# The second feed-forward part's norm and first two weight slots, moved into the output projection's block

## The chip, the cores and the metric

The kernel runs on one NeuronCore of a Trainium2 chip. Times are device microseconds (us) of one execution. The core has five engines that run side by side and wait for each other by semaphores: TensorE (PE; its weight loads are listed as PEld), VectorE (DVE), ScalarE (ACT), GpSimd (POOL) and SyncE (SP), which issues most DMA loads.

## The reference

512 tokens of width 1024 go through two transformer-like blocks. Of the first block the end matters here:

```python
y = hybrid_mixer(u, ...)                      # ends in z @ w_o
x = x + gt2 * rms_norm(y, g_post_mix[l])
h = rms_norm(x, g_pre_ffn2[l]) * (1 + sc3) + sh3
x = x + 0.5 * gt3 * rms_norm(swiglu(h, w_gate2[l], w_up2[l], w_down2[l]), g_post_ffn2[l])
```

where `swiglu` is `(silu(h @ w_gate) * (h @ w_up)) @ w_down` with 2816 inner columns. The second block's modulation, `silu(c) @ w_ada`, does not depend on the tokens, and the kernel computes it during this feed-forward part. After it come a second mixer (latent attention and retention) and a layer of experts, half of the time.

## The kernel before, in words

All large products are made of three TensorE matmuls. Each fp32 operand is split into a rounded high part (ScalarE, `Copy`) and the rest (VectorE, a subtraction), and `split_products` (L192) adds high x high, high x low and low x high into PSUM. Weights come in slots of 1 MB through a ring of two (`WeightStream`): SP loads the raw slot (L237), ScalarE rounds it (`round`, L243), VectorE subtracts (`rest`, L259), TensorE multiplies.

PSUM has 8 banks of 128 x 512 fp32. Tokens are in 4 tiles of 128. `b.x` is the residual, `b.tok` a token-major scratch, `b.feat` a feature-major scratch (8 chunks of 128 features by 512 tokens), `b.rows` six rows of 1024 broadcast to all partitions.

The order of work around the change is written out by hand; every stage is a `Block` in which each engine has its own program, and at the end of a block all engines meet. `end_of_part` (L184) clears the used semaphores and holds an all-engine barrier on top.

1. `stage_gated_up` makes `z`, and at its end the first of four half slots of `w_o` (`first_slot_products`).
2. `stage_project_split` ("o1") multiplies the other three. The last job's two half slots are taken as tiles 0 and 1 of both, then tile 2 of both, then tile 3 of both, so that tiles finish one after the other. `close_act` and `close_dve` work on finished tiles: copy out of PSUM, root mean square of y (`PostNorm.tok_root`, ScalarE), gate and add to the residual (`add_tok`, L691 to L696, VectorE), root mean square of x (`x_root`, L703, ScalarE), scale (`scale`, L711 and L713, VectorE). SP loads one feed-forward slot early into `b.feat`. At the block's end tile 3 isn't added, and tiles 2 and 3 aren't scaled.
3. `end_of_part`, then `stage_norm_close` (L719 on): rest of the norm, rounding of slot 0, 32 transposes (L783) of `b.tok` into all 8 banks, moves with scale and shift into `b.feat` (L766 VectorE, L746 ScalarE), their high and low parts (L749, L751, L757), 512 tokens wide, and the gate half of slot 0's products.
4. `stage_swiglu`: 22 chunks of 128 inner columns in two parts of 12 and 10, then the down projection of each part. For a chunk TensorE makes 48 matmuls of 512 columns (gate, then up); ScalarE takes silu (L1133) and the high part (L1135), VectorE the product (L1201, "gu") and the low part (L1203). Beside it `LateModulation` multiplies 2 MB of `w_ada` per chunk on VectorE (`add`, L282 and L285: eight steps) and TensorE sums it over partitions (`sums`) ahead of the chunk two later. SP issues the loads in the order late 0, slot 2, late 1, slot 3, late 2, and so on.

In the second mixer the first projection "in2" is followed, without an `end_of_part`, by `stage_turn` and the retention stage.

Of the kernel before, what the change touches and what calls it, by code (L numbers as in the profile page):

```python
# [18 lines left out]
F32 = mybir.dt.float32  # L19
F32R = mybir.dt.float32r  # L20
# [132 lines left out]
class Bufs:  # L153
# [10 lines left out]
    def shared_ring(self, own, name):  # L164

        def far(part, shape, dt):
            return own.enter_context(self.nc.sbuf_tensor(f"{name}_{part}", shape, dt, side="right"))

        return (far("raw", [P, 2, SLOT], F32),
                [far(f"first_{part}", [P, DC, S], F32R) for part in ("hi", "lo")],  # L170
                [far(f"second_{part}", [P, DC, S], F32R) for part in ("hi", "lo")])

# [36 lines left out]
class WeightStream:  # L209


    def __init__(self, nc, b, own, tag, raw, pair=None):
# [6 lines left out]
        self.halves = (0, 1)  # L219
        self.bank = lambda n, i: (n % 2) * TT + i  # L220
# [9 lines left out]

    def load(self, sp, n, j, srcs, first=False):

        if not first:
            sp.wait_ge(self.lo_done, n - 1)
        for at, k, src in srcs:
            w = src.shape[-1]
            sp.dma_start(self.raw[:, j, at:at + k * w].rearrange("p (k n) -> p k n", k=k), src).then_inc(self.arrived[j], 16)  # L237

    def round(self, act, n, j, dmas, width=SLOT, first=False):
# [3 lines left out]
        self.nc.scalar.activation(self.hi[:, j, 0:width], self.raw[:, j, 0:width], ACT.Copy).then_inc(self.hi_done, 1)  # L243
# [13 lines left out]
    def rest(self, dve, n, j, width=SLOT):  # L257
        dve.wait_ge(self.hi_done, n + 1)
        self.nc.vector.tensor_tensor(self.lo[:, j, 0:width], self.raw[:, j, 0:width], self.hi[:, j, 0:width],  # L259
# [296 lines left out]
class LateModulation:  # L556
# [3 lines left out]
    def __init__(self, nc, b, tag, src, skip, silu_at, mod_at, count, scales, gates, row_at):  # L560
# [5 lines left out]
        self.w = [[flat[:, 0:4, :], flat[:, 4:8, :]], [flat[:, 8:12, :], b.feat[:, 4:8, :]]]  # L566
# [89 lines left out]
class PostNorm:  # L656
# [29 lines left out]
    def add_tok(self, dve, i):  # L686

        nc, b, n = self.nc, self.b, i - self.gated_from + 1
        if self.gated_from == 0:
# [4 lines left out]
                                       ALU.mult, ALU.mult).then_inc(self.gated, 1)  # L694
        dve.wait_ge(self.gated, n)
# [18 lines left out]


def stage_norm_close(nc, b, tag, scale_at, shift_at, h_hi, h_lo, post_row, ws, load_second, chunks, tiles=None):

    norm = PostNorm(nc, b, tag, post_row, TT - 1, TT - 2)  # L720
    turned = b.sem(f"{tag}_turned")
    moved_dve = b.sem(f"{tag}_moved_by_vector")
    moved_act = b.sem(f"{tag}_moved_by_scalar")
    hi_done = b.sem(f"{tag}_hi_done")
    lo_done = b.sem(f"{tag}_lo_done")

    def factors(k):
        return b.scale_cols[:, scale_at, k:k + 1], b.mod[:, shift_at * DC + k:shift_at * DC + k + 1]

    with nc.Block() as block:  # L730
        @block.sync
        def _(sp):
            load_second(sp)

        @block.scalar
        def _(act):
            norm.x_root(act, TT - 2)
            ws.round_early(act)
            norm.x_root(act, TT - 1)
            if tiles:  # L740
                ws.round(act, 1, 1, *ws.first, first=True)
            act.wait_ge(ws.lo_done, 1)
            for k in range(0, DC, 2):
                scale, shift = factors(k + 1)
                act.wait_ge(turned, k + 2)
                nc.scalar.activation(b.feat[:, k + 1, :], b.ps[:, k + 1, :], ACT.Identity, bias=shift,  # L746
                                     scale=scale).then_inc(moved_act, 1)
                act.wait_ge(moved_dve, k // 2 + 1)
                nc.scalar.activation(h_hi[:, k, :], b.feat[:, k, :], ACT.Copy).then_inc(hi_done, 1)  # L749
                act.wait_ge(moved_act, k // 2 + 1)  # L750
# [3042 lines left out]
```

## Time and profile before

| | us |
|---|---|
| three runs, median (lowest to highest) | 2878.54 (2877.3 to 2880.98) |
| the profiled execution | 2880.23 |
| its span, first to last instruction | 2878.2 |
| TensorE busy | 2765.5 (96%) |
| VectorE busy | 1998.1 (69%) |
| ScalarE busy | 1093.8 (38%) |
| GpSimd busy | 879.7 (31%) |

The mean granted TensorE clock is 0.986 of full. Busy times of engines overlap, so they don't add to the span; TensorE's ends are modelled, and matmuls overlap by part of their length, so the distance between starts is what one costs. All times below are counted from the start of the span.

### The profile page before, as it was taken

What the parts mean: (1) busy time and instruction counts of PE and PEld (TensorE: products, weight loads), DVE (VectorE), ACT (ScalarE), POOL (GpSimd) and SP (SyncE); (2) the same over time, 40 slices, a digit from 0 to 9 for tenths busy, and PEclk for the clock granted to TensorE, in tenths of its full rate; (3) what the DMA queues carried; (4) which work ended last, traced back from release to release, by engine and by line L of the source; (5) the groups of instructions that cost most, each with busy time, mean ns of one, the idle gap of its engine ahead of it and who ended that gap; (6) DMA issues with size and microseconds to landing.
All of it is one profiled execution on the core that took longest, in us unless ns stands there. A gap on an engine that the chain in (4) does not pass through costs nothing. (4 is left out here: it accounts for less than half of the span.)

```text
span 2878.2 us, 37573 instructions
## 1 busy us (share of the span) xinstructions
PE 2765.5 (96%) x14083; PEld 2330.8 (81%) x14083; DVE 1998.1 (69%) x3500; ACT 1093.8 (38%) x1616; POOL 879.7 (31%) x578
## 2 busy tenths in 40 slices
PE   7999999989998999999988999999999999999998
PEld 6777878865787778878656899999899998998776
DVE  7864354777426863356364599897888998998877
ACT  3222244355424222243253336556333333333333
POOL 0000000023110000000021347677777777775220
PEclk9999999999999999999999999999999999999999
DMA  8954422210424953622011235666998888888994
GB/s 280 296 204 131 115 75 94 66 47 16 113 88 136 296 193 88 132 88 83 3 34 61 104 142 180 209 206 212 367 334 322 325 318 319 315 331 318 351 351 184
DMA packets 306537, 541.69 MB, mean 188 GB/s; under 512 B 19288, under 2 KB 199868, under 8 KB 288700
## 3 DMA queue, kind: packets, MB, share of 16 engines
q1 hardware_dynamic: 212704, 376.67, 38.7%
q0 software_dynamic: 36864, 134.23, 12.7%
q10 hardware_dynamic: 56796, 28.45, 3.5%
q8 instruction: 113, 1.85, 0.3%
q14 instruction: 60, 0.49, 0.0%
HBM read 498.90 MB, written 38.82 MB: 187 GB/s over the span
## 5 line engine op out<-in xcount | busy, mean ns | idle before, releaser
L192 PE MATMUL ps<-part_first_hi,part_second_hi 128*128 128x512 f32 (+3 forms) x1088 | 423.7, 389 | 9.7 <-DVE part_second_lo L1003 3.6
L192 PE MATMUL ps<-part_first_lo,part_second_hi 128*128 128x512 f32 (+3 forms) x1088 | 417.5, 384 | 0.0
L192 PE MATMUL ps<-part_first_hi,part_second_lo 128*128 128x512 f32 (+3 forms) x1088 | 417.2, 383 | 0.0
L192 PE MATMUL ps<-query_h_hi,expert_u_hi 128*128 128x384 f32 (+1 forms) x1152 | 398.2, 346 | 2.3 <-DVE query_h_lo L860 2.2
L192 PE MATMUL ps<-query_h_lo,expert_u_hi 128*128 128x384 f32 (+1 forms) x1152 | 394.0, 342 | 0.0
L2571 POOL TENSOR_TENSOR expert_u_lo<-feat,expert_u_hi 128x1024 fp32r<-128x1024 f32 x142 | 349.5, 2462 | 108.7 <-ACT expert_u_hi L2836 107.4
L192 PE MATMUL ps<-expert_v_hi,expert_w_hi 128*128 128x512 f32 x768 | 303.7, 395 | 8.2 <-DVE expert_w_lo L2742 5.5
L192 PE MATMUL ps<-expert_v_hi,expert_w_lo 128*128 128x512 f32 x768 | 301.5, 393 | 0.0
L192 PE MATMUL ps<-expert_v_lo,expert_w_hi 128*128 128x512 f32 x768 | 301.4, 392 | 0.0
L2747 DVE TENSOR_TENSOR expert_v_lo<-peer_s,expert_v_hi 128x1024 fp32r<-128x1024 f32 x128 | 208.9, 1632 | 116.8 <-ACT expert_v_hi L2844 116.0
L259 DVE TENSOR_TENSOR part_second_lo<-part_raw,part_second_hi 128x2048 fp32r<-128x2048 f32 x64 | 146.5, 2289 | 158.2 <-ACT part_second_hi L243 158.2
L192 PEld LDWEIGHTS ps<-part_first_hi,part_second_hi 128*128 128x128 f32 x1088 | 205.7, 189 | 59.5 <-issue 21.0
L2858 ACT ACTIVATE tok<-ps 128x384 f32<-128x384 f32 x128 | 63.0, 492 | 488.5 <-PE ps L192 488.4
L192 PEld LDWEIGHTS ps<-part_first_hi,part_second_lo 128*128 128x128 f32 x1088 | 205.8, 189 | 39.1
L192 PEld LDWEIGHTS ps<-part_first_lo,part_second_hi 128*128 128x128 f32 x1088 | 205.9, 189 | 36.3
L192 PE MATMUL ps<-query_h_hi,expert_u_lo 128*128 128x384 f32 (+1 forms) x1152 | 231.2, 340 | 0.1
L192 PEld LDWEIGHTS ps<-query_h_hi,expert_u_hi 128*128 128x128 f32 x1152 | 216.5, 188 | 11.0 <-issue 2.2
L192 PEld LDWEIGHTS ps<-query_h_lo,expert_u_hi 128*128 128x128 f32 x1152 | 216.4, 188 | 7.4
L192 PEld LDWEIGHTS ps<-query_h_hi,expert_u_lo 128*128 128x128 f32 x1152 | 203.3, 188 | 5.4 <-POOL expert_u_lo L2571 0.4
L243 ACT ACTIVATE part_second_hi<-part_raw 128x2048 fp32r<-128x2048 f32 x64 | 122.5, 1914 | 195.0 <-PE ps L192 154.5
L2844 ACT ACTIVATE expert_v_hi<-peer_s 128x1024 fp32r<-128x1024 f32 x128 | 135.0, 1055 | 146.9 <-PE ps L192 146.9
L1487 POOL COPY mla_k<-latents 128x256 f32<-128x256 f32 x4 | 1.4, 399 | 607.4 <-POOLq L1758 607.4
(508 smaller groups left out, 5505.2 us busy)
## 6 DMA issues: line engine op xcount, KB each, us to landing
feat<-in_expert_u_blocks SPq DMA_DIRECT2D x64, 1024.0 KB, 6.3
peer_s<-in_expert_v_blocks SPq DMA_DIRECT2D x64, 1024.0 KB, 8.8
gate_rows<-expert_gates SPq DMA_DIRECT2D x31, 768.0 KB, 11.4
part_raw<-in_w_down SPq DMA_DIRECT2D x22, 1024.0 KB, 5.0
part_raw<-in_w_gate SPq DMA_DIRECT2D x43, 512.0 KB, 7.6
part_raw<-in_w_up SPq DMA_DIRECT2D x43, 512.0 KB, 8.7
gate_rows<-in_w_mod SPq DMA_DIRECT2D x21, 1024.0 KB, 7.3
gate_rows<-in_w_ada SPq DMA_DIRECT2D x18, 1024.0 KB, 6.7
```

What stands on the lines that cost most here:

```text
L192: return nc.tensor.matmul(out, lhsT, rhs, start=start, stop=stop, skip_group_check=True)
L243: self.nc.scalar.activation(self.hi[:, j, 0:width], self.raw[:, j, 0:width], ACT.Copy).then_inc(self.hi_done, 1)
L259: self.nc.vector.tensor_tensor(self.lo[:, j, 0:width], self.raw[:, j, 0:width], self.hi[:, j, 0:width], ALU.subtract).then_inc(self.lo_don ...
L1487: nc.gpsimd.tensor_copy(dst, src)
L2571: nc.gpsimd.tensor_tensor(u_lo[:, n % 2, :, :], u_raw[:, n // 2 % 2, n % 2, :, :], u_hi[:, n % 2, :, :], ALU.subtract).then_inc(u_lo_done, 1)
L2747: nc.vector.tensor_tensor(v_lo[:, m % 2, :], v_raw[m // 2 % 2][:, m % 2, :], v_hi[:, m % 2, :], ALU.subtract).then_inc(v_lo_done, 1)
L2844: nc.scalar.activation(v_hi[:, m % 2, :], v_raw[m // 2 % 2][:, m % 2, :], ACT.Copy).then_inc(v_hi_done, 1)
L2858: nc.scalar.activation(slots[a % NS], b.ps[:, 6 + a % 2, 0:TD], ACT.Gelu).then_inc(gelu_done, 1)
```

## The change

- `stage_norm_close` is removed. A new class `FeedForwardAhead` (the "entry") carries the feed-forward part's weight stream, the buffers of `h` and the steps of its norm; `stage_project_split` calls them in its own block.
- SP: behind each of the two w_o loads it loads a feed-forward slot (0, 1) into `b.rows`; then late chunk 0, and, once tiles 0 and 1 are turned, slot 2 into `b.tok`.
- ScalarE and VectorE round slots 0 and 1 ahead of the copies out of PSUM, and run moves, high and low parts over pairs of tiles (256 tokens), two feature chunks at a time, between the steps of the post norm. `add_tok` is cut in `gate_tok` and `add_gated`.
- TensorE: transposes of tiles 0 and 1 between the last projection matmuls; then slot 0 for pair 0, slot 1 for pair 0 with the transposes of tiles 2 and 3 inside, slot 0 for pair 1. Slot 1 for pair 1 is the first work of `stage_swiglu`. Each is 48 matmuls of 256 columns.
- `stage_swiglu` with an entry: slot 2 is rounded first, slot 3 behind chunk 1's high part; its rest stands ahead of VectorE's second late add; chunk 2's late sums come behind its products; SP loads slot 3, late 1, late 2.
- PSUM banks 0 to 3 and 4 to 7 swap roles in the gated stage and "o1".
- One `end_of_part` (ahead of the second feed-forward part) goes; one comes ahead of `stage_gated_up` and one after "in2". The raw ring of the part is allocated after the first mixer.

```diff
+    def turn(self, pe, scaled, i):
+        pe.wait_ge(scaled, i + 1)
+        if i >= 2:
+            pe.wait_ge(self.moved_act, DC // 2)
+            pe.wait_ge(self.moved_dve, DC // 2)
+        for k in range(DC):
+            q = k % (DC // 2)
+            ins = self.nc.tensor.transpose(self.b.ps[:, 4 + 2 * (k // (DC // 2)) + i % 2, q * P:(q + 1) * P],
+                                           self.b.tok[:, i, k * P:(k + 1) * P], self.b.const("identity"))
+        ins.then_inc(self.turned, 1)
...
+    def products(self, pe, p, k, slots, last_out=None):
+        at = slice(p * self.PAIR, (p + 1) * self.PAIR)
+        pe.wait_ge(self.lo_done, 4 * p + k // 2 + 1)
+        for j in slots:
+            pe.wait_ge(self.ws.lo_done, j + 1)
+            for m in range(2):
+                if last_out and j == 1 and m == 1:
+                    pe.wait_ge(*last_out)
+                ins = split_products(self.nc, self.b.ps[:, 2 * j + m, at], self.ws.parts(j, (m * DC + k) * P, P),
+                                     (self.h[0][:, k, at], self.h[1][:, k, at]), k == 0, k == DC - 1)
+        return ins
...
@@ stage_swiglu, VectorE
-                        ws.rest(dve, i * 2 + j + 1 + base, 1 - j)
+                        if entry and first:
+                            if j == 0:
+                                ws.rest(dve, 2, 0)
+                        elif not rested:
+                            ws.rest(dve, i * 2 + j + 1 + base, 1 - j)
...
+                        if entry and first and j:
+                            ws.rest(dve, 3, 1)
                         if beside:
...
@@ stage_swiglu, TensorE
-                            if beside:
+                            if beside and not (entry and begins):
                                 late.sums(pe, c - 2, j, begins)
...
+                        if entry and begins and beside:
+                            late.sums(pe, c - 2, j, begins)
...
+                    if part == 0 and entry:
+                        for k in range(DC):
+                            ins = entry.products(pe, 1, k, (1,))
+                        ins.then_inc(ws.used, 1)
+                        for at in range(2, n):
+                            chunk(at // 2, at % 2, begins=at == 2)
+                        late.turn_sums(pe, 0)
...
@@ stage_project_split, ScalarE
+            for j in range(2):
+                entry.ws.round(act, j, j, 32, first=True)
             out(0)
...
-            tok_root(3)
+            for p in range(2):
+                entry.move_by_scalar(act, p, 0)
+                entry.high(act, p, 0)
+                entry.move_by_scalar(act, p, 1)
+                for g in range(1, 4):
+                    entry.high(act, p, g)
+                if p == 0:
+                    norm.x_root(act, 2)
+                    tok_root(3)
+                    norm.x_root(act, 3)
...
@@ stage_project_split, VectorE
+            norm.gate_tok(dve, 2)
+            entry.move_by_vector(dve, 0, 2)
+            entry.low(dve, 0, 0)
+            entry.move_by_vector(dve, 0, 3)
+            entry.low(dve, 0, 1)
+            entry.low(dve, 0, 2)
+            norm.add_gated(dve, 2)
             out(3)
-            norm.add_tok(dve, 2)
+            entry.low(dve, 0, 3)
+            norm.scale(dve, 2)
+            norm.add_tok(dve, 3)
+            norm.scale(dve, 3)
+            entry.move_by_vector(dve, 1, 2)
+            entry.low(dve, 1, 0)
+            entry.move_by_vector(dve, 1, 3)
+            for g in range(1, 4):
+                entry.low(dve, 1, g)
...
@@ stage_project_split, TensorE
+                        if entry and (m, i, k) == (n_slots - 1, TT - 1, HALF // 2 - 1):
+                            entry.turn(pe, norm.scaled, 1)
...
+                    if entry and (m, i) == (n_slots - 2, TT - 1):
+                        entry.turn(pe, norm.scaled, 0)
+                if entry:
+                    last_out = (out_dve, 2 * len(jobs))
+                    for k in range(DC):
+                        entry.products(pe, 0, k, (0,))
+                    for k in range(DC):
+                        entry.products(pe, 0, k, (1,), last_out if k == 0 else None)
+                        if k == DC // 2 - 1:
+                            entry.turn(pe, norm.scaled, 2)
+                        if k == DC - 3:
+                            entry.turn(pe, norm.scaled, 3)
+                    for k in range(DC):
+                        ins = entry.products(pe, 1, k, (0,))
+                    ins.then_inc(entry.ws.used, 1)
...
@@ mixer_one
+        b.end_of_part((gate_first_in,))
         z = b.split_pair(mix, "z", DC)
...
@@ mixer_two
             shared.close()
+            b.end_of_part()
...
@@ build_program
-            b.end_of_part()
```

## Rows read from the trace of the kernel before

**Rows 1.** Timeline of TensorE, 888 to 960: start, length, engine, line, tiles, shape.
```profile
890.80 0.39 PE L192 MATMUL ps<-gated_w_hi,z_lo 128*128 128x512 f32 x1
905.36 0.76 PE L192 MATMUL ps<-part_first_hi,part_second_hi 128*128 128x512 f32 x1 [1.74 <-DVE part_first_lo L757]
...
931.23 0.50 PE L192 MATMUL ps<-part_first_hi,part_second_hi 128*128 128x512 f32 x1
942.73 0.50 PE L192 MATMUL ps<-part_first_hi,part_second_hi 128*128 128x512 f32 x1
```

**Rows 2.** Busy time by stretch: engines (instructions), granted TensorE clock, DMA share, GB/s.
```profile
725.00:735.00 10.00, 10.00 (x40) 8.13 (x40) 9.03 (x16) 6.47 (x13) 0.00 (x0) 0.89 0.53 144
...
905.00:910.00 5.00, 4.64 (x11) 3.70 (x12) 5.00 (x9) 5.00 (x9) 0.00 (x0) 0.50 0.00 0
```

**Rows 3.** The w_o loads (starts, landing times), and DMA issues: KB each, us to landing.
```profile
L237 SPq DMA_DIRECT2D feat<-in_w_o x2: 368/434/500, 858.2 to 858.7; - x2
DMA to landing us min/median/max: 6.4/7.5/8.6
...
feat<-in_w_gate SPq DMA_DIRECT2D x1, 512.0 KB, 3.9
feat<-in_w_up SPq DMA_DIRECT2D x1, 512.0 KB, 5.2
```

**Rows 4.** Timeline of TensorE: transposes at full clock, products of 200 columns.
```profile
413.12 1.04 PE L1012 MATMUL ps<-consts,tok 128*128 128x128 f32 x8
...
445.73 0.28 PE L192 MATMUL ps<-part_first_lo,part_second_hi 128*128 128x200 f32 x1
...
447.52 0.27 PE L192 MATMUL ps<-part_first_hi,part_second_lo 128*128 128x200 f32 x1
```

**Rows 5.** Timelines of ScalarE and VectorE: steps of norm, moves and splits.
```profile
413.76 1.50 ACT L986 ACTIVATE feat<-ps,mod_cols,scale_cols 128x128 f32<-128x128 f32 x4 [0.94 <-PE ps L1012]
...
881.25 1.29 DVE L693 SCALAR_TENSOR_TENSOR tok<-tok,post_stat,gate_rows 128x1024 f32<-128x1024 f32 x1
882.57 1.22 DVE L696 TENSOR_TENSOR residual<-residual,tok 128x1024 f32<-128x1024 f32 x1
...
886.56 0.76 DVE L713 TENSOR_SCALAR tok<-residual,stat 128x1024 f32<-128x1024 f32 x1
...
888.48 1.06 ACT L682 ACTIVATE feat<-tok 128x1024 f32<-128x1024 f32 x1
...
902.90 1.53 DVE L766 TENSOR_SCALAR feat<-ps,scale_cols,mod_cols 128x512 f32<-128x512 f32 x2 [0.43 <-PE ps L783]
...
903.07 0.78 ACT L746 ACTIVATE feat<-ps,mod_cols,scale_cols 128x512 f32<-128x512 f32 x1 [2.65 <-PE ps L783]
903.75 0.62 ACT L749 ACTIVATE part_first_hi<-feat 128x512 fp32r<-128x512 f32 x1
...
908.26 2.56 DVE L757 TENSOR_TENSOR part_first_lo<-feat,part_first_hi 128x512 fp32r<-128x512 f32 x4
```

**Rows 6.** Timelines of ScalarE and VectorE at the start of the feed-forward chunks.
```profile
914.25 1.92 ACT L243 ACTIVATE part_second_hi<-part_raw 128x2048 fp32r<-128x2048 f32 x1 [4.24 <-PEq L730]
...
916.20 2.29 DVE L259 TENSOR_TENSOR part_second_lo<-part_raw,part_second_hi 128x2048 fp32r<-128x2048 f32 x1 [5.38 <-ACT part_second_hi L243]
920.66 0.70 DVE L1201 TENSOR_TENSOR ps<-feat,ps 128x512 f32<-128x512 f32 x1 [2.17 <-ACT feat L1133]
...
923.14 5.47 DVE L285 SCALAR_TENSOR_TENSOR feat<-gate_rows,silu_c,feat 128x512 f32<-128x512 f32 x7
```

**Rows 7.** Release of TensorE's queue at a block's end (L1666), behind `end_of_part` (L187); SP's first load.
```profile
L1666 PEldq EVENT_SEMAPHORE  x3: 51/51/51, 894.8 to 1570.8; - x3
...
L187 PEldq EVENT_SEMAPHORE  x3: 51/51/51, 572.3 to 1572.1; - x3
...
895.75 0.37 SPq L237 DMA_DIRECT2D part_raw<-in_w_gate  x1
```

**Rows 8.** Timeline of TensorE at the start of the gated stage.
```profile
724.21 0.77 PE L192 MATMUL ps<-gated_h_hi,gated_w_hi 128*128 128x512 f32 x1 [3.67 <-DVE gated_h_lo L2123]
```

More of the change, by code:

```diff
@@ L1036, in gate_up_slot, with stage_swiglu @@
     ws.load(sp, n, j, [(0, DC, wg[:, :, cols]), (DC * P, DC, wu[:, :, cols])], first)
-def stage_swiglu(nc, b, tag, wg, wu, w_down, h_hi, h_lo, ws, late, post_row, early, ahead):
+def stage_swiglu(nc, b, tag, wg, wu, w_down, h_hi, h_lo, ws, late, post_row, early, ahead, entry=None):
     wd = w_down.rearrange("a (k p) n -> p (a k) n", p=P)
@@ L1137, in _ @@
                     if part == 0:
-                        ws.round(act, 1, 1, 32, SLOT, first=True)
+                        if entry:
+                            ws.round(act, 2, 0, 64)
+                        else:
+                            ws.round(act, 1, 1, 32, SLOT, first=True)
                         chunk(0, 0, prepare=False, first=True)
-                        chunk(0, 1, first=True)
+                        chunk(0, 1, prepare=not entry, first=True)
                         with act.Fori(1, n // 2 - 1) as i:
@@ L1191, in _, with chunk @@
                     base, c0, n = slots[part], firsts[part], counts[part]
-                    def chunk(i, j, first=False, last=False, beside=True):
+                    def chunk(i, j, first=False, last=False, beside=True, rested=False):
                         c = i * 2 + j + c0
@@ L1212, in _ @@
                         chunk(0, 1, True)
-                        with dve.Fori(1, n // 2 - 1) as i:
+                        if entry:
+                            chunk(1, 0, rested=True)
+                            chunk(1, 1)
+                        with dve.Fori(2 if entry else 1, n // 2 - 1) as i:
                             chunk(i, 0)
@@ L1511, in ahead_of @@
 def ahead_of(nc, b, tag, scale_at, shift_at, w, cols, ring):
-    raw, first, second = ring
+    first, second = ring[0:2]
+    raw = ring[2]
     w = w.rearrange("a k n -> (a k) n")
@@ L1656, in out @@
                 evacuate(dve, last, (i,), nc.vector.tensor_copy, out_dve)
+            for j in range(2):
+                entry.ws.rest(dve, j, j)
             out(1)
@@ L1670, in _ @@
                     job_slot(ws, sp, jobs, m)
+                    if entry:
+                        entry.slot(sp, m - loaded)
+                if entry:
+                    sp.wait_ge(entry.ws.lo_done, 2)
+                    entry.late.load(sp, 0, 0, True)
+                    sp.wait_ge(entry.turned, 2)
+                    entry.slot(sp, 2)
                 if early:
@@ L1680, in _ @@
                         job_round(ws, act, jobs, m)
-                    if early and m == n_slots:
+                    if (early or entry) and m == n_slots:
                         close_act(act)
@@ L1693, in _ @@
                         job_rest(ws, dve, jobs, m)
-                    if early and m == n_slots:
+                    if (early or entry) and m == n_slots:
                         close_dve(dve)
```

215 lines of the change are left out of this document (100 added, 115 removed).

## The prediction

> **What bounds the kernel now.** I read the page first (TensorE busy 96% of the span, its clock at full almost throughout), then the busy time by stretch around the place of the change, then the timelines of TensorE, VectorE and ScalarE there, and last the waits. TensorE sets the time, so a gain can only come from where it stands idle or runs at half clock. At the seam between the output projection of the first mixer and the second feed-forward part the last projection matmul starts at 890.80 and the first feed-forward product at 905.36 [rows 1]; between them lie 32 transposes. The clock falls at this seam: 0.50 is granted at 905 to 910, the 1.2 GHz level [rows 2]. What comes next is the place that decides: the products of the third weight slot start at 931.23 and those of the fourth at 942.73 [rows 1]. From the fourth slot on, TensorE first sums a chunk of late modulation, and needs VectorE's additions for it.
>
> **The forecast in one sentence.** TensorE does get its two first slots done about 9 us earlier, but VectorE, which computes the late modulation, does not start earlier, TensorE waits for it ahead of the fourth slot, only some 2.7 us are left there, and two new all-engine barriers and one longer stretch at half clock take them back.
>
> **1. Loads in the projection's block.** Before, the two w_o loads are issued at 858.2 and 858.7 and land after 6.4 and 8.6 us, at 864.6 and 867.3: 1 MB in 2.7 us [rows 3]. The gate and up halves of a slot, 0.5 MB each, landed 3.9 and 5.2 us after issues that one queue makes 0.4 us apart, so 1.7 us apart, and 1 MB of them takes 3.4 us [rows 3]. Now one such slot stands between the two w_o loads, and the second lands at 867.3 + 3.4 = 870.7, entry slot 1 at about 874.1. ScalarE's rounding of that w_o slot (1.92) then ends at 872.65 and VectorE's rest (2.29) at 875.0 [rows 6]. TensorE wants it at 891.03 - 6 x 2.72 = 874.7 (six units of 12 matmuls at 0.2265 us; 891.03 is the last start plus one). So about 0.4 us late; bounds 0 (TensorE is behind) and 1.5 us (a slower queue). The two roundings and rests of the entry slots (4 us on each engine) lie in idle time until out(0) at 877.6 and are free; were loads 1.2 us later still, out(0) would move.
>
> **2. Norm and first products, in the projection's block.** Eight transposes at full clock show 1.04 us with their drain, 0.9 us of pace [rows 4]. Tile 2 and half of tile 3 end at 891.03 + 0.4 - 2.72 = 888.7. Then 8 transposes, 6 matmuls (1.36), 8 transposes and the drain: both tiles of the first pair are turned at T = 892.0. Their chain: two moves by ScalarE of 256 columns, each between a quarter of 1.50 us (128 columns) and 0.68 (512, starts 903.07 to 903.75), about 0.48; one rounding 0.62; one rest 0.64 [rows 5]. First product at T + 2.4 = 894.4 against 893.3 at which TensorE is free: idle 1.1 us.
> Products are now 256 columns wide, 6 per chunk and slot, 192 in place of 96. The trace has no such split product; from 445.73 to 447.52 there are 16 steps with 200 columns, 0.112 us each [rows 4], and 512 columns take 0.2265 to 0.232. The line between them gives 0.133 at most, 256/2.4 GHz plus the 13 ns that the wide ones show gives 0.120. I take 0.121: near the 200-column row. 192 x 0.121 = 23.2 us against 96 x 0.2265 = 21.7 us, 1.5 us more (bounds +0 and +4).
> VectorE's order then decides. From T: move 0.9 (two of 256 columns; two of 512 took 1.53), low, move, low, low until T + 4.5; add_gated 1.22; out(3) 0.7; low; scale(2) at T + 7.35. ScalarE's tok_root(3) follows x_root(2) and ends at T + 8.85; then 0.2 + 1.3 + 1.2 for add_tok(3), x_root(3) 1.55 (square 1.06 and its tail), scale(3) 0.95 with its reciprocal: T + 14.2 = 906.2 [rows 5]. TensorE has meanwhile slot 0 (5.8), three quarters of slot 1 (4.4) and the third turn, some 11.5 us from 894.4 with small waits, and meets the fourth turn at about 906.2. Turn, 1.2; then the same 2.4 us chain for the second pair, of which 1.5 us are covered: second pair starts at 909.8, runs 48 x 0.121 = 5.8, and the block ends, with its ordinary boundary, at B = 916.1. The block before's counterpart boundary was 914.2, where ScalarE starts the second slot [rows 6]. So the new block of the feed-forward part begins two microseconds later than the old one, though with three of four product groups done.
>
> **3. What is late next.** TensorE has 48 x 0.121 = 5.8 us left of slot 1 and would finish slots 0 and 1 at 921.9, against 930.9 before (931.23 less 0.35 for the sums): the 9 us. VectorE, in the order of the new code, does after B: wait for ScalarE's rounding of slot 2 (1.95), rest(2) 2.3, gu(0) and gu_lo(0) with ScalarE between (1.97 from one start to the next step's), late.add(0) 5.9: B + 12.1. Then gu(1), and behind it ScalarE's gu_hi(1) and round(3): until B + 15.3; rest(3) 2.2; late.add(1) 5.9: B + 23.4 [rows 6]. TensorE's sums before the fourth slot wait for this last add. With 0.4 for wait and sums its products start at B + 23.8 = 939.9, against 942.73: gain 2.8 us, less 0.1 for round-off, 2.7. TensorE alone would have been there at 933.8 (921.9 and one slot of 11.5 and the sums), so some 6 us go into a new wait. Before, the fourth slot had no such wait: it starts one ordinary slot of 11.5 us behind the third [rows 1]. Behind it VectorE needs per slot 2.3 + 0.7 + 0.7 + 5.9 and 0.7 of waits, 10.3 against TensorE's 11.5, so no further wait, and the 2.7 us last to the end. The loads for slots 2 and 3 come earlier than needed and cost nothing.
>
> **4. The barriers.** The end-of-part call is not dropped; it is at two new places (ahead of the gated stage, and after the second mixer's first projection) for one removed. The removed one is inside the 14.6 us seam above and so already counted. One costs, from TensorE's release at the end of a block (1570.8) to its release behind the call (1572.1), 1.3 us; at 894.8 it is about 0.95, since the first load behind it starts at 895.75 [rows 7]. I take 1.1 each, 2.2 us; bounds 1.9 and 3. Both stand where all engines are waiting already, nothing covers them.
>
> **5. The clock ahead of the gated stage.** TensorE waited 3.67 us there until 724.21, and its first matmul is 0.77 long [rows 8]; from 725 to 735 the mean granted clock is 0.89 [rows 2], which is 2.2 us of that stretch at 1.2 GHz, some 3 us in all. One more microsecond of idle may change nothing, or keep the clock low as long again, as it was low through all of 905 to 910 at the other seam. Three us more at half clock are 1.5 us of work: the extra lies between 0 and 1.6 us. I take 0.8.
> The Trainium skill says (TensorE: Matmul & The Clock Gate, Part 1) that a pause of several microseconds returns the array to half clock; by that rule the new seam, whose pauses are all below 1.5 us, stays at full clock, while the pause ahead of the gated stage, the old and the new, is long enough to lose it. The same page (Part 3, what overlaps and what doesn't) says that a weight load overlaps matmuls in flight only when its row group differs, at about 107 ns for 128 columns. By it a 200-column product would take some 0.19 us, the trace has 0.112 [rows 4], so the load is hidden here; that rule is the third rival.
>
> **Sum.** -2.7 + 2.2 + 0.8 = +0.3 us. Against the profiled execution (span 2878.2, run 2880.23) this is a span of 2878.5. The shown runs have their median at 2878.54, within 1.7 us of the profiled one; the prediction goes by that median: 2878.8 us.
>
> **Rivals.**
> - VectorE is not waited for (the adds run ahead, or the order lets TensorE pass): then the whole 9 us stay, less 2.2 and 0.8: 2872.5. For it: TensorE is the bound nearly everywhere. Against: the sums are in the fourth slot's path by the code, and add(1) can't end before B + 23. Chance 0.06.
> - Seam slower than worked out, mechanism at the block's end: ScalarE and VectorE share one chain (moves, roots, rests), and each microsecond by which scale(3) is later moves B, and through late.add(1) the fourth slot, one for one. It decides from 2.7 us on at B = 918.8; with 5 us more waits (each of its twenty or so steps 0.25 us longer) and both barriers at 1.3 us, and half clock during the pauses, the time is 2878.8 + 5 + 1 + 1 = 2885.8. For it: the chain is serial. Against: each step has its row. Chance 0.05.
> - Weight loads bind narrow products: 96 matmuls of 512 become 192 at 0.22, 42 us instead of 23 for them, of which some 14 us lie ahead of B: 2893. The 200-column rows speak against it. Chance 0.01.
> - The clock takes other stretches than at 723.8: since every later idle place is met at another moment, half-clock stretches of 3 to 7 us may grow or shrink, plus or minus 3 us: 2876 to 2882, still no change. Chance 0.2.
> - The forecast, within 2.5 us: 0.68.
>
> **Chances.** A difference of 0.2% is 5.8 us, about what can be told from no change. Faster: the first rival, plus a little: 0.08. Slower: second and third and a little: 0.08. The rest, 0.84, within. The range takes in the bounds of the terms (gain 1 to 5, barriers 1.9 to 3, clock 0 to 1.6, other stretches 2): 2874.5 to 2882.5.
>
> **What would show it.** Right: no half clock from 891 to 922 and beyond; pauses of about 1 us ahead of the first products of each pair; 256-column products 0.12 apart; TensorE free of slot 1 at about 922 and then, one slot later, a wait of some 6 us for VectorE's add line ahead of the fourth slot, which starts at about 940 plus the shift of the barrier at 721. TensorE's pause ahead of the gated stage 4.8 us instead of 3.67, that after the second mixer's projection 2.1 instead of 1.05. Wrong: a fourth slot with no wait for the add, narrow products above 0.15, half clock inside the new seam.

## The result, and the profile after

Over twenty runs each, the changed kernel takes 2885.16 us (2879.44 to 2893.0) and the one before 2880.88 (2876.86 to 2886.18): ratio 1.0016, 95% interval [1.0009, 1.0023], so 4.6 us slower (2.6 to 6.6). I had forecast no change. The difference is smaller than the 0.2% that I called tellable, but with this many runs it is told. The kernel before is itself 2.3 us slower over twenty runs (2880.88) than over the three from which I forecast (2878.54), so 2.3 us of the distance between my 2878.8 and 2885.16 are the starting point, and the rest the change. The profiled execution has a span of 2881.5 us (2883.29 as a run) against 2878.2: 3.3 us more.

First the waits of TensorE from 700 to 1000, after the change (engine, tile and line, what it waited for: us in total, times, longest):

```profile
PE ps L195 <- DVE feat L293: 6.2, 1, 6.2
PE ps L195 <- DVE gated_h_lo L2215: 4.6, 1, 4.6
PE ps L195 <- DVE part_first_lo L1031: 2.2, 2, 1.1
PE ps L195 <- DVE gated_w_lo L267: 1.4, 2, 1.2
```

The first three were forecast: at the top the wait for VectorE's late sum, then the longer pause ahead of the gated stage (3.67 before, [rows 8]), and the two of 1.1 us ahead of the pairs. Of the last line's 1.4 us, 1.2 lie ahead of the first w_o load and are the same in the kernel before; only 0.28 are new. The timeline of TensorE shows where they stand (start, length, engine, line, tiles, shape, idle before and its releaser):

```profile
725.18 0.76 PE L195 MATMUL ps<-gated_h_hi,gated_w_hi 128*128 128x512 f32 x1 [4.63 <-DVE gated_h_lo L2215]
...
877.18 0.50 PE L195 MATMUL ps<-gated_w_hi,z_hi 128*128 128x512 f32 x1 [0.28 <-DVE gated_w_lo L267]
...
893.21 1.04 PE L996 MATMUL ps<-consts,tok 128*128 128x128 f32 x8
...
896.75 0.38 PE L195 MATMUL ps<-part_first_hi,part_second_hi 128*128 128x256 f32 x1 [1.12 <-DVE part_first_lo L1031]
...
897.09 0.28 PE L195 MATMUL ps<-part_first_hi,part_second_lo 128*128 128x256 f32 x1
897.21 0.28 PE L195 MATMUL ps<-part_first_hi,part_second_hi 128*128 128x256 f32 x1
...
911.81 0.38 PE L195 MATMUL ps<-part_first_hi,part_second_hi 128*128 128x256 f32 x1 [1.07 <-DVE part_first_lo L1031]
...
941.85 0.66 PE L195 MATMUL ps<-feat,consts 128*32 128x128 f32 x8 [6.16 <-DVE feat L293]
942.44 0.80 PE L195 MATMUL ps<-part_first_hi,part_second_hi 128*128 128x512 f32 x1
943.03 0.63 PE L195 MATMUL ps<-part_first_lo,part_second_hi 128*128 128x512 f32 x1
943.46 0.63 PE L195 MATMUL ps<-part_first_hi,part_second_lo 128*128 128x512 f32 x1
...
946.08 0.39 PE L195 MATMUL ps<-part_first_hi,part_second_hi 128*128 128x512 f32 x1
946.31 0.39 PE L195 MATMUL ps<-part_first_lo,part_second_hi 128*128 128x512 f32 x1
```

The reader is to see two things. The fourth slot's products start at 942.44, before the 942.73 of [rows 1] although everything ahead runs 2 us late. And from 943.03 they are 0.43 us apart, from 946.08 on 0.23: half clock (the 1.2 GHz level) behind the wait. The busy time by stretch says the same (busy us and instructions of PE, PEld, DVE, ACT, POOL; granted clock; DMA share; GB/s):

```profile
726.00:731.00 5.00, 5.00 (x14) 3.84 (x14) 5.00 (x9) 5.00 (x12) 0.00 (x0) 0.54 0.11 31
889.00:913.00 24.00, 21.76 (x160) 19.93 (x159) 16.91 (x30) 15.43 (x31) 0.00 (x0) 1.00 0.17 45
934.00:942.00 8.00, 1.84 (x18) 1.09 (x21) 7.75 (x10) 0.60 (x1) 0.00 (x0) 0.80 0.99 306
942.00:946.00 4.00, 4.00 (x17) 2.90 (x14) 3.14 (x6) 2.40 (x2) 0.00 (x0) 0.55 0.72 229
```

The seam of the projection, 889 to 913, is at 1.00 now (905 to 910 was at 0.50, [rows 2]); 934 to 946 is not. A mean of 0.80 over 8 us is 3.2 us at the 1.2 GHz level, 0.55 over 4 us is 3.6: 6.8 us in all, of which the second half falls on work. VectorE, for which TensorE waits, in order:

```profile
920.27 2.29 DVE L267 TENSOR_TENSOR part_second_lo<-tok,part_second_hi 128x2048 fp32r<-128x2048 f32 x1 [5.73 <-ACT part_second_hi L251]
922.48 0.69 DVE L1227 TENSOR_TENSOR ps<-feat,ps 128x512 f32<-128x512 f32 x1
...
924.95 5.48 DVE L293 SCALAR_TENSOR_TENSOR feat<-gate_rows,silu_c,feat 128x512 f32<-128x512 f32 x7
...
933.50 2.29 DVE L267 TENSOR_TENSOR part_second_lo<-part_raw,part_second_hi 128x2048 fp32r<-128x2048 f32 x1 [1.11 <-ACT part_second_hi L251]
...
938.59 3.12 DVE L293 SCALAR_TENSOR_TENSOR feat<-feat,silu_c 128x512 f32<-128x512 f32 x4
```

It is one chain with little air in it from 920.27 to 941.7. ScalarE comes last: its first step opens the block of the feed-forward chunks, and its silu steps mark the chunks' ends. One chunk of 128 inner columns uses one weight slot, so the fourth silu (955.12) closes the fourth slot:

```profile
918.32 1.91 ACT L251 ACTIVATE part_second_hi<-tok 128x2048 fp32r<-128x2048 f32 x1 [4.67 <-PEq L1734]
924.47 0.60 ACT L1152 ACTIVATE feat<-ps 128x512 f32<-128x512 f32 x1 [0.67 <-PE ps L195]
...
955.12 0.60 ACT L1152 ACTIVATE feat<-ps 128x512 f32<-128x512 f32 x1 [10.29 <-PE ps L195]
```

**Where 3.3 us come from.** I cut the span at marks that both traces have: the first gated matmul, the issue of the first w_o load (858.25 and 860.28), the silu of the fourth chunk (953.95 and 955.12), the first matmul of the retention (1392.77 and 1396.29), the end. The stretches grow by +0.97 (the pause ahead of the gated stage), +1.06, -0.86 (the seam: here the change was to gain), and +2.35; behind the retention's start -0.2. The +2.35 has two places in TensorE's timeline: a wait that was 0.75 and is 1.87 now, +1.12, and the barrier ahead of the retention, 1.05 before and 2.06 now. The kernel before (L192, L1772), then the changed one:

```profile
1046.50 0.50 PE L192 MATMUL ps<-part_second_hi,ffn_gu_hi 128*128 128x512 f32 x1 [0.75 <-DVE part_second_lo L259]
...
1392.77 1.94 PE L1772 MATMUL ps<-consts,ret_q 128*128 128x128 f32 x16 [1.05 <-PEq L1666]
```

```profile
1048.80 0.50 PE L195 MATMUL ps<-part_second_hi,ffn_gu_hi 128*128 128x512 f32 x1 [1.87 <-DVE part_second_lo L267]
...
1396.29 1.94 PE L1864 MATMUL ps<-consts,ret_q 128*128 128x128 f32 x16 [2.06 <-PEq L190]
```

### The profile page after: what moved, and what is told of

Read it like the earlier page. It is cut to its first block and busy times, and to the rows that moved or that the text cites. A ratio compares the mean times of both kernels' runs of the same rounds, so it can differ in the third digit from the quotient of the medians.

```text
span 2881.5 us, 37783 instructions
## 1 busy us (share of the span) xinstructions
PE 2763.4 (96%) x14179; PEld 2333.1 (81%) x14179; DVE 2000.4 (69%) x3504; ACT 1094.4 (38%) x1620; POOL 879.9 (31%) x578
## 3 DMA queue, kind: packets, MB, share of 16 engines
q8 instruction: 114, 1.87, 0.3%
## 5 line engine op out<-in xcount | busy, mean ns | idle before, releaser
L195 PE MATMUL ps<-part_first_hi,part_second_hi 128*128 128x512 f32 (+4 forms) x1120 | 429.3, 383 | 11.5 <-DVE part_second_lo L934 3.6
L195 PE MATMUL ps<-part_first_lo,part_second_hi 128*128 128x512 f32 (+4 forms) x1120 | 422.4, 377 | 0.0
L195 PE MATMUL ps<-part_first_hi,part_second_lo 128*128 128x512 f32 (+4 forms) x1120 | 422.2, 377 | 0.0
L195 PEld LDWEIGHTS ps<-part_first_hi,part_second_hi 128*128 128x128 f32 x1120 | 211.6, 189 | 60.7 <-issue 18.9
L195 PEld LDWEIGHTS ps<-part_first_hi,part_second_lo 128*128 128x128 f32 x1120 | 211.6, 189 | 37.6
L195 PEld LDWEIGHTS ps<-part_first_lo,part_second_hi 128*128 128x128 f32 x1120 | 211.9, 189 | 34.8
```

Source lines behind the costliest of these rows:

```text
L195: return nc.tensor.matmul(out, lhsT, rhs, start=start, stop=stop, skip_group_check=True)
```

## The experiments

**Theory.** The wait ahead of the fourth slot costs more than its length: it takes the clock down, and what the seam gained is given back. The two barriers and the load wait at 1048 make up the rest. **Rivals.** (A) The new barriers alone are the loss. (B) The half clock ahead of the gated stage is. (C) It is chance, a clock stretch or a load that falls elsewhere in each kernel. Each table row is one kernel. The ratio, with its interval, is to the kernel before as timed in the same group of runs; its median in the groups was 2880.88 (for after), 2880.85 (b_two_ends, a_light_add, a_busy_wait, a_add_early), 2881.5 (a_again, a_split, a_warm_gated, a_split_all) and 2881.61 (the other three), so ratios compare better than medians. An interval's half-width of 0.0009 is 2.6 us. The two stretches (us) and the granted clock are from one profile each.

```
kernel         median   ratio  [95% interval]     gated to w_o   w_o to 4th silu   clock 930-950
before             -       -                          134.04          95.70           1.00
after           2885.16  1.0016 [1.0009, 1.0023]      135.10          94.84           0.83
a_again         2886.12  1.0014 [1.0005, 1.0023]      134.20          96.06           0.74
b_two_ends      2883.30  1.0005 [0.9996, 1.0013]      135.17          94.66           1.00
a_light_add     2876.91  0.9983 [0.9974, 0.9992]      134.96          86.79           1.00
a_busy_wait     2880.94  0.9997 [0.9988, 1.0006]      134.84          93.37           1.00
a_add_early     2880.16  0.9996 [0.9986, 1.0007]      135.05          92.15           1.00
a_split         2878.15  0.9992 [0.9982, 1.0001]      134.98          88.19           1.00
a_split_late    2878.32  0.9986 [0.9977, 0.9995]      134.15          86.57           1.00
a_warm_gated    2885.90  1.0015 [1.0006, 1.0024]      132.58          96.04           0.74
a_split_warm    2876.22  0.9983 [0.9974, 0.9993]      132.55          87.66           1.00
a_split_all     2874.30  0.9978 [0.9969, 0.9987]      132.61          86.62           1.00
b_warm_gated    2878.93  0.9996 [0.9987, 1.0005]      132.59          95.33           1.00
```

In the last column the clock is below full only in the three profiles in which the wait of 6.2 us is left empty. That speaks against (C) for this stretch.

**The barriers by themselves** (b_two_ends): the kernel before with the two calls.

```
         latents.close()
+        b.end_of_part((gate_first_in,))
...
             shared.close()
+            b.end_of_part()
```

> The kernel before with the two new end-of-part calls (ahead of the gated stage, and after the second mixer's first projection) and nothing else of the change. Theory A (the calls and the clock behind the first of them cost what the changed kernel's trace shows, 1.0 + 1.1 us at the gated stage and 1.0 us at the retention stage): 3.1 us more than before, TensorE's pause ahead of the gated stage 4.6 in place of 3.7 us, half clock there 6.8 in place of 3.4 us. Rival B (the calls are not the cost, the loss sits in the feed-forward part): under 1 us more.

Measured 1.0005 [0.9996, 1.0013], +1.4 us (-1.2 to +3.7).

```profile
723.60 0.77 PE L192 MATMUL ps<-gated_h_hi,gated_w_hi 128*128 128x512 f32 x1 [4.63 <-DVE gated_h_lo L2123]
...
1393.16 1.94 PE L1772 MATMUL ps<-consts,ret_q 128*128 128x128 f32 x16 [2.03 <-PEq L187]
```

The profile has the pause ahead of the gated stage at 4.63 us and the one ahead of the retention at 2.03, 1.0 more each, and the gated stage 1.1 us longer, just as in the changed kernel. That is 3.1 us by these stretches where the ratio shows 1.4; both zero and 3.1 lie inside the interval. One of the 3.1 comes back in the seam, 94.66 in place of 95.70, where the clock granted from 889 to 913 is 0.79 in place of 0.72. The two ratios, 1.0016 and 1.0005, stand 3.2 us apart, hardly more than their joint uncertainty, so this run by itself doesn't show that (A) is only a part of the loss. But these 3.1 us were in my forecast (2.2 and 0.8), beside a gain of 2.7 in the seam; the question left is where that gain went.

**The wait taken away** (a_light_add): of the late sums of chunks 0 and 1, seven of eight steps are left out, so their values are not the sums.

```
+        if light:
+            self.nc.vector.tensor_scalar(self.acc[:, j, :], self.w[j][0][:, 0, :], ..., None, ALU.mult).then_inc(self.part, DC)
+            return
```

> The changed kernel, with VectorE's late modulation of chunks 0 and 1 cut from eight steps to one each (the rest of these two sums is left out). Theory A (VectorE's additions make TensorE wait ahead of the fourth slot, and this wait also drops the clock): the 6.2 us wait goes, no half clock at 938 to 946, the products of the fourth slot start near 936 and not 942, the whole is some 7 us (5.5 to 8) below the changed kernel, so about 3 us below the kernel before. Rival B (another wait, for a load or for the rounding, takes the place): under 2 us gained.

Measured 0.9983 [0.9974, 0.9992], about 9 us under the changed kernel and 4.9 under the one before, more than the 5.5 to 8 and 3 expected. The timeline of its TensorE:

```profile
934.80 0.65 PE L195 MATMUL ps<-feat,consts 128*32 128x128 f32 x16
...
935.38 0.50 PE L195 MATMUL ps<-part_first_hi,part_second_hi 128*128 128x512 f32 x1
```

No idle before the sums, products at full pace, the fourth silu 86.79 us behind the w_o load: 8.9 sooner than before, 8.1 sooner than after. So the 9 us that TensorE is ahead at the third slot are real, and VectorE's sum is what takes them.

**The clock of the wait alone** (a_busy_wait): the wait stays, TensorE fills it with products into a bank that nobody reads.

```
+                            if entry and part == 0 and c == 3:
+                                for _ in range(22):
+                                    mm(nc, b.ps[:, 7, :], h_hi[:, 0, 0:P], h_hi[:, 0, :], True, True)
```

> The changed kernel with 22 filler matmuls of 512 columns (5 us) into the idle PSUM bank 7 while TensorE waits ahead of the fourth slot. Theory A (the wait itself costs the clock, 6.8 us at half rate, of which some 3.5 us hit the fourth slot's products): no half clock near 940, 1.7 us less than the changed kernel, the fourth slot still starts at about 942. Rival B (clock falls there for another reason, or the fillers only delay): no gain, or up to 1 us more.

```profile
933.83 5.29 PE L195 MATMUL ps<-part_first_hi 128*128 128x512 f32 x22 [0.16 <-DVE part_second_lo L267]
939.73 0.43 PE L195 MATMUL ps<-feat,consts 128*32 128x128 f32 x8 [0.62 <-DVE feat L293]
940.09 0.50 PE L195 MATMUL ps<-part_first_hi,part_second_hi 128*128 128x512 f32 x1
```

In the same timeline the sums still wait for VectorE (0.62 us behind the fillers), but take 0.43 in place of 0.66, the first product 0.50 in place of 0.80, and 930 to 950 is granted 1.00. The stretch to the fourth silu is 93.37: 1.5 under after, 2.7 under its repeat. Against before it is 2.33 shorter, and the gain forecast for it was 2.7. The sums start 81.78 us behind the w_o load, 81.57 in after: this separates the wait's length from its clock, and only the clock was changed. The ratio, 0.9997 [0.9988, 1.0006], is some 5 us under the changed kernel, where 1.7 were expected: more than the stretch explains. Its profile also lacks most of the wait at 1048 (0.59 us); what is left is within the uncertainty of the two ratios.

**The sum moved, whole** (a_add_early): `late.add` of chunk 0 at the end of VectorE's program in the projection's block.

```
+                            if not (entry and first and j == 0):
+                                late.add(dve, c, j, i + c0 // 2, first)
...
             for g in range(1, 4):
                 entry.low(dve, 1, g)
+            entry.late.add(dve, 0, 0, 0, True)
```

> The changed kernel with VectorE's late addition of chunk 0 moved from the feed-forward block to the end of the projection's block, where VectorE is idle for 5.7 us; all the work is done. Theory A (VectorE's chain sets the fourth slot's start): add(0) hides beside slot 0 of the second pair, slot 3's rest and add(1) end some 5 us earlier, the wait ahead of the fourth slot falls to about 1 us, full clock is kept, and the whole is 6 to 7 us below the changed kernel, about 2 us below the kernel before. Rival B (the addition delays the block's end, so everything moves with it): no gain, or 1 us more.

The block's end now waits for it. ScalarE's first step behind it, in the timeline:

```profile
920.77 1.91 ACT L251 ACTIVATE part_second_hi<-tok 128x2048 fp32r<-128x2048 f32 x1 [7.15 <-PEq L1736]
```

TensorE at the same place:

```profile
920.89 0.36 PE L195 MATMUL ps<-part_first_hi,part_second_hi 128*128 128x256 f32 x1 [2.95 <-PEq L1736]
...
921.53 0.42 PE L195 MATMUL ps<-part_first_lo,part_second_hi 128*128 128x256 f32 x1
921.74 0.41 PE L195 MATMUL ps<-part_first_hi,part_second_lo 128*128 128x256 f32 x1
```

ScalarE's idle time is 7.15 us in place of 4.67, and TensorE has a wait of 2.95 us at the boundary, in place of 0.47, with half clock behind it (256-column products 0.21 apart in place of 0.12). The fourth silu comes at 92.15, 2.7 earlier than after; the ratio is 0.9996 [0.9986, 1.0007], 5.8 us under the changed kernel, again more than the stretch, and not clear of the kernel before. The wait ahead of the fourth slot fell to 0.92, as expected; most of it was turned into a shorter one at the boundary, which I had not expected.

**The changed kernel again** (a_again), in another group of runs.

> The changed kernel, unaltered, timed beside the next ones on one chip. Theory A: 2 to 4 us more than the kernel before; again a half-clock stretch near 939, 6.8 us long, and one of 6.8 us at the gated stage. Rival B (the clock stretches are chance): one of them is missing. The later load of the first down-projection slot (1.1 us later in the first trace) is chance by both.

1.0014 [1.0005, 1.0023]: the loss holds. The wait is 6.16 us once more, but 930 to 950 is granted 0.74 on average, 10.4 us at half clock against 6.8 in the first profile, and the stretch to the fourth silu is 96.06, longer than before's 95.70. The wait at 1048 is there too, 1.91. At the gated stage only 0.16 of the 1.06 us are found again. So the half clock behind the wait comes again each time, but its amount doesn't. This profile's execution (2891.64) is the slowest of its eleven: against the profile of after it has 6.3 us more behind the retention's start, and 1.5 more between the wait at 1048 and there, neither explained.

**The sum moved, in pieces** (a_split): four of its steps at the end of the projection's block, three behind the boundary ahead of the third slot's `rest`, one at the old place.

```
+            entry.late.steps(dve, range(0, 4))
...
                             if j == 0:
+                                late.steps(dve, range(4, 7))
                                 ws.rest(dve, 2, 0)
...
+                            if entry and first and j == 0:
+                                late.steps(dve, range(7, 8))
+                            else:
+                                late.add(dve, c, j, i + c0 // 2, first)
```

> The changed kernel with the eight steps of late addition 0 laid into three idle places of VectorE: four at the end of the projection's block, three ahead of slot 2's rest, one behind gu_lo(0); all the work is done. Theory A (VectorE's chain sets the fourth slot's start, and the earlier move failed only because it held up the end of the block by 2.5 us): block end as in the changed kernel (918.3 if the gated stage is alike), fourth slot's products at about 938 in place of 942.4, no half clock there, 6 us below the changed kernel, 2 to 3 us below the kernel before. Rival B (loads of late chunk 1 or slot 3 are next): products of the fourth slot not before 941.

```profile
916.27 1.92 ACT L251 ACTIVATE part_second_hi<-tok 128x2048 fp32r<-128x2048 f32 x1 [4.67 <-PEq L1752]
```

```profile
934.81 0.43 PE L195 MATMUL ps<-feat,consts 128*32 128x128 f32 x8 [1.17 <-DVE feat L293]
935.16 0.50 PE L195 MATMUL ps<-part_first_hi,part_second_hi 128*128 128x512 f32 x1
```

The first row is ScalarE's, the others TensorE's: the boundary is where it was (58.07 us behind the w_o load, 58.04 in after), the wait is 1.17 in place of 6.16, and the fourth silu at 88.19. The fourth slot's products start at 937.2 on the changed kernel's axis, forecast about 938. With all work done and the same barriers the ratio is 0.9992 [0.9982, 1.0001]: 6.3 us under the changed kernel of the same group (forecast 6) and 2.3 under the kernel before, which the interval just fails to tell from zero. The theory holds for the seam, and the barriers, all still in this kernel, don't keep the change from breaking even.

**The gated stage's clock** (a_warm_gated): the changed kernel with three fp32 filler products (listed as six) in the pause ahead of that stage.

```
             def _(pe):
+                warm_up(nc, b, 3)
                 for m in range(DC):
```

> The changed kernel with three filler matmuls (fp32, 512 columns, 2.6 us at full clock) at the start of the gated stage, where TensorE waits 4.6 us. Theory A (idling ahead of the gated stage costs the clock): no half clock after 725, about 2 us less than the changed kernel. Rival B (the idle time ahead of the fillers is enough, the clock falls anyway): half-clock stretch of 3.4 or 6.8 us stays, 0 to 1 us gained.

```profile
719.08 2.81 PE L195 MATMUL ps<-consts 128*128 128x512 f32 x6 [1.59 <-PEq L190]
722.12 0.47 PE L195 MATMUL ps<-gated_h_hi,gated_w_hi 128*128 128x512 f32 x1 [0.23 <-DVE gated_h_lo L2216]
```

The first gated product takes 0.47 in place of 0.76, and the stage up to the w_o load is 132.58, 2.5 us less than 135.10 and 1.6 less than in a_again. Yet the ratio is where it was, 1.0015 [1.0006, 1.0024] against 1.0014, where 2 us less were expected: rival (B), the half clock of the gated stage as the whole loss, finds no support. In the seam this profile has 930 to 950 at 0.74 again, and 96.04 to the fourth silu. Against the first profile of after, 1.2 of the 2.5 us are lost there; where the rest of it goes in the median, this run doesn't say.

**All three cures** (a_split_all): the pieces, the fillers, and the sums of late chunk 1 behind the fourth slot's products.

```
-                            if beside and not (entry and begins):
+                            if beside and not (entry and (begins or c == 3)):
...
-                        if entry and begins and beside:
+                        if entry and (begins or c == 3) and beside:
```

> The last two edits together, and the sums of late chunk 1 behind the fourth slot's products in place of ahead of them. Theory A: the fourth slot starts without waiting (936.0 on the changed kernel's time axis, when its weights are there), the fifth waits 1 us or less for its weights' rest; one us better than the split alone plus whatever the fillers give: 7 to 9 us below the changed kernel, 3 to 5 below the kernel before. Rival B (VectorE stays behind and the wait comes back ahead of the fifth slot in full): no better than the split alone.

2874.3 us, 0.9978 [0.9969, 0.9987]: 4.0 us under a_split and 6.3 under the kernel before, 10.4 under the changed one, each more than expected (7 to 9 and 3 to 5 for the last two). Busy time by stretch of this kernel, the same columns as above:

```profile
723.00:731.00 8.00, 8.00 (x37) 6.61 (x36) 8.00 (x15) 6.46 (x13) 0.00 (x0) 1.00 0.43 117
889.00:913.00 24.00, 21.30 (x166) 19.97 (x165) 17.84 (x30) 12.68 (x26) 0.00 (x0) 1.00 0.17 45
934.00:946.00 12.00, 12.00 (x67) 9.44 (x66) 10.48 (x13) 4.96 (x4) 0.00 (x0) 1.00 1.10 363
```

TensorE is busy for all 12 us from 934 to 946, at full clock in all three places.

**Which cure brings what** (b_warm_gated, a_split_late, a_split_warm): the fillers in the kernel before, and the best version without its fillers, or without its moved sums. Their edits are those above.

> The kernel before with three fp32 filler products (2.8 us of TensorE) in the wait ahead of its gated stage, and nothing else. It asks how much of the gain of the best version is the fillers' alone. By the clock theory the half-clock stretch at 723.8 (3.4 us before) goes, and the gated stage reaches its first output-projection load 1.2 to 1.5 us sooner after its start (132.6 in place of 134.0); the seam between 890 and 912 keeps its half clock. Time 1 to 2 us under the kernel before. By the rival, that the half clock only moves to the next idle place, the seam shows longer stretches and the time does not change.

> The kernel after with the first late sum's steps split into VectorE's idle places and the sums of late chunk 1 put behind the fourth slot's products, but no fillers ahead of the gated stage. By the theory that the wait behind the fourth slot's sums cost 1.2 us of idle and the fillers 2 to 2.5 us, this runs about 1 us below the split alone (2878.2) and 2 to 3 above the best version (2874.3): 2876 to 2877. From the issue of the first output-projection load to the third slot's end of silu 86.6 us, as in the best version. By the rival, that all differences of this size are chance of the later stages, it runs the same as either within 1 us without that segment being shorter.

> The kernel after with the split steps and the fillers ahead of the gated stage, but the sums of late chunk 1 left ahead of the fourth slot. By the theory: gated stage 132.6 us from its start to the first output-projection load, seam 88.2 us to the third silu, as in the split version, together 1.6 us longer than the best version: 2875.5 to 2876.5. By the rival that the half clock only moves, the seam or the place at 1437 shows more of it and the time is that of the split alone, 2878.

(What the last two texts call the third slot and third silu is the fourth here.) The stretches came as expected: 132.59 in b_warm_gated, 86.57 in a_split_late, 132.55 in a_split_warm, where the seam took 87.66 instead of 88.2. The fillers are worth 1.2 us in the kernel before, 2.6 in the split version and 2.3 in the split version with moved sums (0.0009 and 0.0008 of the time), each no larger than the half-width of an interval, so none is told from zero by itself, but of one sign; only a_warm_gated, whose fourth slot still waits, gained nothing. The moved sums give 1.7 without fillers and 1.4 with them, within the intervals too; a_split_late was expected at 2876 to 2877 and took 2878.3. Against the kernel before with the same fillers the best version is 0.0018 faster, 5.2 us, with a joint half-width of some 3.7. That is what the change gives when VectorE keeps up.

## Why the prediction was wrong

**The step that failed** is the last one of part 3, with what part 5 says of the new seam. I worked out a new wait of some 6 us, and put it into the sum as idle time only. In part 5 I priced the clock of a pause of one more microsecond ahead of the gated stage at up to 1.6 us, and said of the new seam only that its own pauses are below 1.5 us. The longest new pause, one weight slot behind it, I didn't put to that question. Of the 2.7 us gain, 2.3 reached the start of the products (942.44 against 942.73 + 2.03), and 0.86 the end of the chunk in one profile, -0.36 and -0.34 in two others (a_again, a_warm_gated). So the clock took 1.5 to 2.7 us, from two thirds of the gain to all of it; a_busy_wait, which changes only that, has 2.33 of the gain at the chunk's end. The bounds that I gave this gain, 1 to 5 us, missed it for the same reason. The rule from the Trainium skill that I named (TensorE: Matmul & The Clock Gate, Part 1: a pause of several microseconds returns the array to half clock) speaks of just such a wait. The trace agrees with it at 6.16 us. I applied it to the pauses below 1.5 us and to the gated stage, and not to the wait of 6 us from my own part 3.

**The other steps.** Corrected by the 2.03 us by which the traces stand apart at the w_o load:

- Loads (part 1): ScalarE's rounding of the second w_o slot starts at 872.89 - 2.03 = 870.86, forecast 870.7. Right; TensorE's wait for that slot is 0.28 us (877.18), forecast about 0.4.
- Turned, first pair product, second pair: 892.2, 894.7, 909.8; forecast 892.0, 894.4, 909.8. Idle 1.12 and 1.07. Products of 256 columns 0.12 apart. The chain of some twenty steps was right to 0.3 us.
- Block end B: 916.3, forecast 916.1. VectorE's two sums behind it: the last sum ends about B + 23.4, as forecast, and TensorE's wait is 6.16 (some 6).
- Barriers (part 4): +0.97 and +1.01, forecast 1.1 each. Right.
- Clock ahead of the gated stage (part 5): +1.06 in the profile, +0.16 in a_again; forecast 0.8 within 0 to 1.6. Right.
- Not foreseen: the first wait in the down products, 0.7 us in the three kernels built on the one before (0.75, 0.69, 0.68) and 1.65 to 1.95 in eight of ten built on the changed one, 0.59 and 1.25 in the other two. In the profile ScalarE, which waits for the slot's load, starts 10.8 us after its issue, in place of 9.65. It adds 1.1. What delays the load wasn't separated: it isn't the wait in the seam, since a_split_all, without that wait, has 1.95. That it is the change's doing is only suggested by the ten profiles.

**The sum again**, from measured terms: seam -0.9 to +0.4, barriers 2.0, gated stage 0.2 to 1.1, load wait 1.1. That is 2.4 to 4.6 us, which meets the interval of 2.6 to 6.6. The barriers and the gated stage, which I had forecast, are thus 2.2 to 3.1 of it; what turned no change into a loss is that the seam's gain isn't there to pay for them. Against my sum of +0.3 the seam is 1.8 to 3.1 us worse, the load wait 1.1 worse, the barriers 0.2 better and the gated stage between 0.3 worse and 0.6 better. Some of the difference between medians, which a single profile's stretches can't show, stays open: behind the retention's start the profiles lie between 1482.6 and 1493.2 us with no order that follows the edits, and the ratios of b_two_ends (+1.4), a_busy_wait and a_add_early (5 to 6 us under after) differ from their stretches by 1 to 3 us.

**The rivals on record.** VectorE not waited for: it was, but the case can be seen in a_light_add: the 9 us stay (86.79 against 95.70), and the ratio of 0.9983 is 4.9 us under the kernel before, where the rival's price was 6.0. The seam slower than worked out: no. Weight loads binding narrow products: no, 0.12 us each. The clock in other stretches, plus or minus 3: this is what happened in kind, and I had it as chance at 0.2; but it had a place and a cause in my own working, and came in all three profiles with the empty wait.

## What to carry to other kernels

When a change turns a seam into a wait, price the wait twice: its length, and the clock of the work behind it; here 6.2 us of idle TensorE cost 1.5 to 2.7 us more. Ask of every engine on the path whether it moved too: TensorE was 9 us ahead, VectorE was not, and only spreading VectorE's sum over its idle places made the gain real. Where a wait can't be shortened, products that nobody reads kept the clock here, and delayed the work behind them by 0.2 us at most, since they ended before the wait did.

## What the runs showed of the hardware

- The same wait of 6.16 us was followed by different amounts of half clock, 6.8 us in one profile and 10.4 in two (mean clock 0.83 and 0.74 from 930 to 950), so one profile's price of a pause is uncertain by more than 1 us.
- Fillers of 2.8 us in a pause of 4.6, which leave 1.6 us idle ahead of them, kept full clock; so did fillers of 5.3 us in one of 6.2. The pauses of 1.1 us ahead of the pairs cost no clock: 885 to 913 was at 1.00 in all ten profiles built on the changed kernel. A pause of 2.95 us (a_add_early) did: the mean clock from 918 to 928 was 0.83, some 3.4 us at half clock.
- Shifts of a microsecond early on show up elsewhere: behind the retention's start the same code takes 1482.6 to 1493.2 us. An edit worth 1 to 2 us is better read from its stretch than from the end time.
